# The late value product in passes 128 columns wide, half of them moved to later units of the attention

## The edit

The value product is made in eight tiles of 128 tokens by 128 columns in place of four of 128 by 256: first the four blocks of tokens for head 2, in units 2 to 9 as before, twelve passes in a unit, and then the four for head 3, in units 10 to 13, 24 passes in a unit. The mixing of head 2 waits for the first four tiles, that of head 3 for all eight. ScalarE takes eight tiles of 128 columns. Each matmul has half the columns, and there are twice as many of them, each with its own load of 128 x 128 weights.

```diff
--- before.py
+++ after.py
@@ -1163,8 +1163,8 @@
     A, wide = A_HEADS, NB1 * P
     units = [(h, b) for h in range(A) for b in range(NB1)]
     U = len(units)
-    T_COUNT, PASSES = 2, 3 * KD
-    N_AT, N_END = 2, 2 + 2 * NB1
+    T_COUNT, N_COUNT, PASSES = 2, 2 * NB1, 3 * KD
+    N_AT, N_WHOLE = 2, 10
     late_0 = panels.tiles_before(columns_late)
     first_half, last_half = range(0, PASSES // 2), range(PASSES // 2, PASSES)
     w_hi, w_lo = panel_view(c.hi[a_side], late), panel_view(c.lo[a_side], late)
@@ -1218,9 +1218,10 @@
                     act.wait_ge(c.product_ready.sem, COUNT_START + late_0 + T_COUNT)
                     act.activation(c.hi[a_side][:], c.raw[b_side][:], ACT.Copy).then_inc(c.hi_made.sem, 1)
 
-                def take_rows(t):
-                    act.wait_ge(c.product_ready.sem, COUNT_START + late_0 + T_COUNT + t + 1)
-                    act.activation(cell.rows[:, t, AV_LATE - 1024:AV_LATE - 1024 + 256], late_bank[:, 0:256], ACT.Copy,
+                def take_rows(r):
+                    t, u = r % NB1, P * (r // NB1)
+                    act.wait_ge(c.product_ready.sem, COUNT_START + late_0 + T_COUNT + r + 1)
+                    act.activation(cell.rows[:, t, AV_LATE - 1024 + u:AV_LATE - 1024 + u + P], late_bank[:, 0:P], ACT.Copy,
                                    scale=norm.rstd[:, t:t + 1]).then_inc(c.act_took.sem, 1)
 
                 act.preload_act_table_set("natural_log_exp_and_others")
@@ -1234,8 +1235,10 @@
                         copy_turned(n - 2)
                     if n == N_AT - 1:
                         rows_high()
-                    if N_AT <= n < N_END and (n - N_AT) % 2 == 1:
+                    if N_AT <= n < N_WHOLE and (n - N_AT) % 2 == 1:
                         take_rows((n - N_AT) // 2)
+                    if N_WHOLE <= n < N_WHOLE + NB1:
+                        take_rows(n - N_WHOLE + NB1)
 
             @block.gpsimd
             def _(pool):
@@ -1248,7 +1251,7 @@
                 pool.wait_ge(c.rows_cleared.sem, c.rows_cleared.at(1))
                 pool.tensor_copy(cell.values[:, :, :, B_D:2 * B_D],
                                  cell.rows[:, :, BV:BV + B_KV * B_D].rearrange("p t (g n) -> p t g n", g=B_KV))
-                pool.wait_ge(c.product_ready.sem, COUNT_START + late_0 + T_COUNT + NB1)
+                pool.wait_ge(c.product_ready.sem, COUNT_START + late_0 + T_COUNT + N_COUNT)
                 for t in (*keys_low[0], *query_low[0:2]):
                     pool.memset(t.bitcast(F32), 0.0)
                 pool.wait_ge(c.scores_ready.sem, c.scores_ready.at(2 * NB1 * (A - 1)))
@@ -1291,8 +1294,8 @@
                     h, b = units[n]
                     if n == 0:
                         pe.wait_ge(c.dve_took.sem, c.dve_took.at(2))
-                    if (h, b) == (2, 0):
-                        pe.wait_ge(c.act_took.sem, c.act_took.at(NB1))
+                    if b == 0 and h >= 2:
+                        pe.wait_ge(c.act_took.sem, c.act_took.at(NB1 * (h - 1)))
                     pe.wait_ge(c.turned_out.sem, c.turned_out.at(n + 1))
                     pe.wait_ge(c.mix_out.sem, c.mix_out.at(n))
                     for t in range(NB1):
@@ -1308,18 +1311,19 @@
                     if passes[-1] == PASSES - 1:
                         done.then_inc(c.product_ready.sem, 1)
 
-                def row_passes(t, passes):
+                def row_passes(r, passes):
+                    t, u = r % NB1, P * (r // NB1)
                     if passes[0] == 0:
                         pe.wait_ge(c.hi_made.sem, COUNT_START + rows_late + 1)
-                        if t == 0:
+                        if r == 0:
                             pe.wait_ge(c.dve_took.sem, c.dve_took.at(1))
                         else:
-                            pe.wait_ge(c.act_took.sem, c.act_took.at(t))
+                            pe.wait_ge(c.act_took.sem, c.act_took.at(r))
                     for m in passes:
                         k, w, v = (m // 2, w_hi, (parts.hi, parts.lo)[m % 2]) if m < 2 * KD else (m - 2 * KD, w_lo, parts.hi)
-                        if t == 0 and m == 2 * KD:
+                        if r == 0 and m == 2 * KD:
                             pe.wait_ge(c.lo_made.sem, COUNT_START + rows_late + 1)
-                        done = pe.matmul(late_bank[:, 0:256], v[:, k, t * P:(t + 1) * P], w[:, k, :], start=(m == 0),
+                        done = pe.matmul(late_bank[:, 0:P], v[:, k, t * P:(t + 1) * P], w[:, k, u:u + P], start=(m == 0),
                                          stop=(m == PASSES - 1))
                     if passes[-1] == PASSES - 1:
                         done.then_inc(c.product_ready.sem, 1)
@@ -1328,25 +1332,30 @@
                 pe.wait_ge(c.lo_made.sem, COUNT_START + columns_late + 1)
                 column_passes(0, range(PASSES))
                 for n in range(U + 3):
-                    opens = N_AT <= n < N_END and (n - N_AT) % 2 == 0
-                    closes = N_AT <= n < N_END and (n - N_AT) % 2 == 1
-                    t = (n - N_AT) // 2
+                    opens = N_AT <= n < N_WHOLE and (n - N_AT) % 2 == 0
+                    closes = N_AT <= n < N_WHOLE and (n - N_AT) % 2 == 1
+                    whole = N_WHOLE <= n < N_WHOLE + NB1
+                    r = (n - N_AT) // 2 if opens or closes else n - N_WHOLE + NB1
                     if n < U:
                         score(n)
                     if n < T_COUNT:
                         column_passes(1, (first_half, last_half)[n])
                     if closes:
-                        row_passes(t, last_half[0:quarter])
+                        row_passes(r, last_half[0:quarter])
                     if 2 <= n <= U + 1:
                         turn(n - 2)
                     if closes:
-                        row_passes(t, last_half[quarter:])
+                        row_passes(r, last_half[quarter:])
                     if opens:
-                        row_passes(t, first_half[0:quarter])
+                        row_passes(r, first_half[0:quarter])
+                    if whole:
+                        row_passes(r, first_half)
                     if n >= 3:
                         mix(n - 3)
                     if opens:
-                        row_passes(t, first_half[quarter:])
+                        row_passes(r, first_half[quarter:])
+                    if whole:
+                        row_passes(r, last_half)
 
             @block.vector
             def _(dve):
@@ -1401,7 +1410,7 @@
                         scale_mixed(n - 3)
     for counter, n in ((c.staged_hi, 2 * A), (c.staged_lo, 2 * A), (c.scores_ready, 2 * U), (c.logits_made, 2 * U), (c.exp_made, 2 * U),
                        (c.weights_made, U), (c.turned, U), (c.turned_out, U), (c.mixed, U), (c.mix_out, U), (c.dve_step, 2 * U),
-                       (c.rows_cleared, 4), (c.dve_took, T_COUNT), (c.act_took, NB1)):
+                       (c.rows_cleared, 4), (c.dve_took, T_COUNT), (c.act_took, N_COUNT)):
         counter.base += n
 
 
@@ -1413,6 +1422,11 @@
 def N_tiles(tiles):
 
     return [("N", t, 0, 256) for t in range(tiles)]
+
+
+def half_rows(tiles):
+
+    return [("N", t, u, u + P) for u in (0, P) for t in range(tiles)]
 
 
 def copy_out(who, eng, out, psum):
@@ -1463,7 +1477,7 @@
                                 Segment(1, columns(weight_in, 1024, 256), N_tiles(NB1), scaled_rows_into(rows, start=AV)),
                                 Segment(2, columns(weight_in, 1536, 256), N_tiles(NB1), scaled_rows_into(rows, start=AG, func=ACT.Silu))])
     late = Product(c, KD, 256, [Segment(1, columns(weight_in, 768, 256), T_tiles(), None),
-                                Segment(1, columns(weight_in, AV_LATE, 256), N_tiles(NB1), None)])
+                                Segment(1, columns(weight_in, AV_LATE, 256), half_rows(NB1), None)])
     out = Product(c, KD, 256, [Segment(4, columns(weight_out, 0, 256), T_tiles(), None)])
     return into, late, out
 
```

## The computation

```
proj = h @ w_in[l]
aq, ak, av, ag, bq, bk, bv, bg = split(proj)     # av: 512 columns, 4 heads of 128
for each head h and block of 128 queries b:
    sc = q (2 x 64 wide) . k + bias              # two score maps
    p = softmax(sc)
    a = p[0] - lam * p[1]
    o[h, b] = a @ av[:, h]
```

## Baseline

| what | value |
|---|---|
| median of 3 runs | 2362.22 us (2361.15 to 2365.75) |
| profiled execution | 2361.15 us, span 2359.4 us |
| TensorE matmuls busy, whole span | 2246.6 us (95%) |
| VectorE busy, whole span | 1108.3 us (47%) |
| stage of the first attention, layer 0 / layer 1 | about 158 to 225 us / 501 to 568 us of the span |
| busy from 197 to 206 us (units 9 and 10): TensorE / VectorE | 9.00 / 7.04 us of 9.00 us |
| busy from 206 to 213 us (units 11 to 13): TensorE / VectorE | 6.34 / 6.79 us of 7.00 us |
| busy from 206 to 213 us: ScalarE / GpSimd | 5.42 / 2.59 us of 7.00 us |
| granted TensorE clock 165 to 221 us / 221 to 245 us | 1.00 / 0.79 |

### Profiler output for the unedited kernel

How to read it: one execution, slowest core, us unless ns; L and a number is a source line. 1 busy time by engine, 2 the same in 40 slices (tenths; PEclk the granted TensorE clock), 3 DMA queues, 4 the chain that set the end, 5 groups by cost and what they waited for, 6 DMA issues and landing times. The chain is left out here.

```text
span 2359.4 us, 35623 instructions
## 1 busy us (share of the span) xinstructions
PE 2246.6 (95%) x14900; PEld 1994.3 (85%) x14900; DVE 1108.3 (47%) x1655; ACT 975.7 (41%) x1412; POOL 657.5 (28%) x507
## 2 busy tenths in 40 slices
PE   7998998998999999997999999999999989999998
PEld 5886568886579987896799999999889889988987
DVE  2457524557532215696544434444555544443443
ACT  5345643345634325525523322334555533322322
POOL 2012322113222714236312312322332412320321
PEclk9999998999999999998999999999999999999999
DMA  5341022220022220122033233322111113324322
GB/s 188 121 147 47 0 72 82 90 72 6 1 95 73 72 82 23 50 81 82 26 92 108 79 86 99 94 79 85 54 54 37 37 48 92 94 74 114 90 80 73
DMA packets 235215, 175.64 MB, mean 74 GB/s; under 512 B 7732, under 2 KB 230060, under 8 KB 234544
## 3 DMA queue, kind: packets, MB, share of 16 engines
q1 hardware_dynamic: 235056, 173.37, 24.6%
HBM read 171.20 MB, written 10.09 MB: 77 GB/s over the span
## 5 line engine op out<-in xcount | busy, mean ns | idle before, releaser
L332 DVE TENSOR_TENSOR panel_lo<-panel_raw,panel_hi 128x2048 fp32r<-128x2048 f32 (+2 forms) x148 | 326.8, 2208 | 285.8 <-ACT panel_hi L324 285.8
L324 ACT ACTIVATE panel_hi<-panel_raw 128x2048 fp32r<-128x2048 f32 (+2 forms) x153 | 272.1, 1778 | 365.1 <-PE product L421 256.4
L421 PE MATMUL product<-scaled_hi,panel_hi 128*128 128x272 f32 (+2 forms) x1232 | 282.4, 299 | 2.6 <-PEq L477 1.4
L421 PE MATMUL product<-scaled_lo,panel_hi 128*128 128x272 f32 (+2 forms) x1232 | 282.9, 299 | 0.0
L421 PE MATMUL product<-scaled_hi,panel_lo 128*128 128x272 f32 (+2 forms) x1232 | 282.8, 299 | 0.0
L434 PE MATMUL product_banks<-panel_hi,scaled_hi 128*128 128x256 f32 x848 | 239.9, 283 | 5.7 <-DVE scaled_lo L3630 4.8
L434 PE MATMUL product_banks<-panel_lo,scaled_hi 128*128 128x256 f32 x848 | 238.4, 281 | 0.0
L434 PE MATMUL product_banks<-panel_hi,scaled_lo 128*128 128x256 f32 x848 | 238.3, 281 | 0.0
L421 PEld LDWEIGHTS product<-scaled_hi,panel_hi 128*128 128x128 f32 x1232 | 196.5, 188 | 11.7 <-issue 2.9
L421 PEld LDWEIGHTS product<-scaled_hi,panel_lo 128*128 128x128 f32 x1232 | 195.5, 188 | 7.5
L421 PEld LDWEIGHTS product<-scaled_lo,panel_hi 128*128 128x128 f32 x1232 | 194.5, 188 | 6.7
(11 more groups left out here) (522 smaller groups left out, 5209.5 us busy)
## 6 DMA issues: line engine op xcount, KB each, us to landing
panel_raw<-in_w_in_dram SPq DMA_DIRECT2D x26, 1024.0 KB, 5.4
panel_raw<-in_ffn_w_gate_dram SPq DMA_DIRECT2D x44, 512.0 KB, 4.0
panel_raw<-in_ffn_w_up_dram SPq DMA_DIRECT2D x44, 512.0 KB, 5.3
panel_raw<-in_ffn_w_down_dram SPq DMA_DIRECT2D x32, 704.0 KB, 4.7
panel_raw<-in_even_w_in_dram SPq DMA_DIRECT2D x21, 1024.0 KB, 5.2
panel_raw<-in_odd_w_in_dram SPq DMA_DIRECT2D x12, 1024.0 KB, 5.1
panel_raw<-in_w_out_dram SPq DMA_DIRECT2D x8, 1024.0 KB, 6.1
panel_raw<-in_even_w_out_dram SPq DMA_DIRECT2D x8, 768.0 KB, 4.9
```

The source lines that it names most:

```text
L324: act.activation(c.hi[g % 2][:, 0:used], c.raw[g % 2][:, 0:used], ACT.Copy).then_inc(c.hi_made.sem, 1)
L332: dve.tensor_tensor(c.lo[g % 2][:, 0:used], c.raw[g % 2][:, 0:used], c.hi[g % 2][:, 0:used].bitcast(F32), ALU.subtract).then_inc(c.lo_made ...
L421: done = pe.matmul(banks[b], weight(w, k), a[:, k, u:v], start=(k == 0 and x == 0), stop=(k == chunks - 1 and x == 2))
```

## Forecast, written ahead of the run

It took TensorE's passes in the first attention, paced by weight loads, to be on the path: 9.9 us more in units 10 to 13, less 0.4 and 0.3, 9.2 us a layer; 2362.2 + 18.5 = 2380.7, predicted 2380.5 us, range 2373 to 2387.

## On the chip

Change in run time: +0.66%.

The changed kernel took 2378.07 us (median; 2376.61 to 2380.63), against 2361.96 us before (median of four runs): a ratio of 1.0066, 95% interval 1.0049 to 1.0084, so 16 us slower, between 12 and 20. The execution that the profiler took was a longer one, 2383.11 us, span 2381.3 us.

The account below looks back on a forecast made before the run.

Parts of the forecast that it names:

- a pass 256 columns wide costs 0.12 us and lies on the path: First attention, before the change: (3.85 - 2.38) / 12 = 0.12 us of TensorE time for each wide pass.
- a pass of 128 columns costs 0.112 us: Narrow passes, first attention: they advance at the pace of weight loads, so half the width saves almost nothing.
- units 10 to 13, which had no passes before and now have 24 each, would take 20.3 us: First attention, each layer: 5.07 us a unit, 20.3 us for four against 10.39 us, 9.9 us more.
- units 2 to 9, with twelve passes each as before, would save 0.4 us a layer: First attention: twelve passes a unit at 0.115 us in place of 0.12 us save about 0.4 us.
- 0.3 us would come back behind unit 13: First attention, each layer: some 0.3 us regained at unit 14, where VectorE has caught up.
- The sum, 9.2 us a layer and 18.5 us in all: First attention in both layers: the net slowdown, all on the path, since the next stage awaits the last unit's mixing.
- The way to no slowdown: First attention: all narrow passes at 0.06 us, time about 2360.5 us; given little, chance 0.04 for within 0.2%.
- The clock in the next stage: Stage after the first attention: TensorE kept busier may hold its clock longer, worth at most a few us.

## Afterwards

### Why the prediction was right

The main cause of the 16 us: half the columns in a pass make it hardly cheaper, because TensorE started one matmul with weights of its own only every 0.111 us when these were 128 x 128, and the change makes 192 such passes in a layer where there were 96. Doubling the columns of all 192 passes again added only 4.4 us (2382.5 against 2378.1 us), and halving the columns of weights, with the 128 streamed columns left alone, brought a pass from 0.111 to 0.06 us. Up to 256 columns the count of loads is the price, and the columns hardly are.

- That a pass 256 columns wide costs 0.12 us and lies on the path, read from a unit with twelve passes (3.85 us) and one without (2.38 us): right. The passes stand 0.117 us apart, and the rest of the 1.47 us goes where the passes begin and end between other matmuls.
- That a pass of 128 columns costs 0.112 us, read from two narrow fp32r matmuls of another stage that started 0.11 us apart: right, 0.111 us in the changed kernel. The Trainium skill, page "TensorE: Matmul & The Clock Gate", section "LDWEIGHTS (loading the stationary operand)", gives a load as P / 1.2 ns with P the columns of weights; by it an estimate of 107 ns for 128 and of 53 ns for 64 columns. The trace agrees for 128 columns, with 0.111 us from pass to pass; for 64 columns the 0.06 us measured only bound the load from above, since streaming 128 columns takes about as long (0.058 us, estimated as a quarter of the 0.233 us of 512 columns).
- That units 10 to 13, which had no passes before and now have 24 each, would take 20.3 us in place of 10.39 us: right, 20.05 us. Before, VectorE set their pace at about 2.65 us for each after the first, and TensorE had only 0.2 to 0.3 us of room in them; 24 passes are 2.66 us.
- That units 2 to 9, with twelve passes each as before, would save 0.4 us a layer: half of what came, 0.80 us. The term had been worked out with 0.115 us for a narrow pass, where the next term used 0.112 us. The kernel before with half the columns in each pass and the old count of passes showed the same 30.44 us for these units.
- That 0.3 us would come back behind unit 13, where VectorE has caught up: 0.19 us came.
- The sum, 9.2 us a layer and 18.5 us in all, was 8.66 us a layer and 17.3 us in all by the trace, and 16.1 us (12 to 20) by the medians. The time forecast, 2380.5 us, was 2.4 us above the 2378.1 us measured.
- The way to no slowdown that was named, narrow passes at 0.06 us because in the last attention a matmul started that long after one of 128 columns: it did not happen. The prediction held against it that this stood behind a wide matmul, and the trace of the kernel before bears that out. Where 272 or 400 columns went ahead of the narrow matmul, as in the rows below, the next one started 0.06 us after it in 31 of 32 cases; where 144 columns did, it started 0.10 to 0.11 us after it in 15 of 16. At 128 columns of weights no row of narrow passes kept 0.06 us; at 64 columns it did.

```profile
1648.13 0.29 PE L3428 MATMUL stick_z<-q_hi,k_low 128*128 128x272 f32 x1
1648.26 0.23 PE L3433 MATMUL stick_z<-stick_never,stick_eye 128*128 128x128 f32 x1
1648.32 0.28 PE L3428 MATMUL stick_z<-q_hi,k_twice 128*128 128x144 f32 x1
```

- The clock in the next stage, named as worth at most a few us: from the first transpose of that stage to its first mixing layer 0 took 14.91 us in place of 15.35 us, layer 1 15.14 us in place of 14.92 us, so 0.2 us in all.
- The place of the passes is not the cause. With all of them in units 2 to 9 and none in 10 to 13 the kernel took 2388.8 us, 10.7 us above the changed one. At full clock a unit with 24 passes took 5.01 us there too, and units 10 to 13 were back at 10.4 us. The excess over the changed kernel has a cause of its own: the 24 passes in unit 2 came to the low part of the value weights before VectorE had made it, TensorE stood still for 1.69 us, and its clock was 0.50 for the 9 us that followed, in each layer, some 12 us for both. Without them it would still be about 2377 us, and not the 2362 us of the kernel before.

### What to carry to other kernels

Count weight loads as well as columns. A tile cut in two along its moving side has twice the loads, and its halves are cheaper only down to the width whose streaming takes as long as a load. Here that is near 256 columns: 512 columns took 0.233 us and 256 took 0.117 us, but 128 still took 0.111 us. Where part of a tile's work is to go later, cutting it between its passes, as the kernel before does with twelve in one unit and twelve in the next, leaves their number alone. Cutting it along the side of the weights would halve each load but stream every column twice; no run tried that. And room in later units is worth only what those units' rows show, here 0.2 to 0.3 us each against 2.66 us of passes.

### What the runs showed of the hardware

- With 128 columns streamed, a matmul with its own load starts every 0.111 us with 128 columns of weights and every 0.06 us with 64. With 128 columns of weights, 256 streamed columns make it 0.117 us and 512 make it 0.233 us: load and stream overlap, and the longer one sets the pace.
- With all narrow passes in units 2 to 9, one wait of 1.69 us after one of 0.58 us was followed by 9 us at a granted clock of 0.50, although TensorE was busy for 8.87 us of them. With waits of 0.58 and 0.64 us at the same place, in the changed kernel, the clock stayed at 1.00, and so it did with 0.58 and 1.47 us, in the kernel with half the columns and half the weights. In both layers the longest wait and the lower clock came together; what else would have brought the clock down was not tried.
